# A head's running maxima by a broadcast load instead of two products, half query products, and another order of the first loads

**Profiler page.** The page is one execution under the profiler, slowest core; times in us unless marked ns, Lnnn a source line. Parts: engine busy times, 40 slices in busy tenths (PEclk is TensorE's granted clock), DMA queues, the critical chain, the costliest instruction groups (busy, mean ns, idle before and its releaser), DMA issues.

```text
span 3698.3 us, 58900 instructions
## 1 busy us (share of the span) xinstructions
PE 3518.3 (95%) x20872; PEld 3087.6 (83%) x20872; DVE 2823.9 (76%) x3747; ACT 1175.1 (32%) x1917; POOL 1154.9 (31%) x1002
## 2 busy tenths in 40 slices
PE   7999999999997999997899999999999999999997
PEld 3688888888885774456899999999999999999995
DVE  2555665665666115989799999999999999999998
ACT  1222312322322212118533333333333333333331
POOL 1344444444441633111222222222222222222231
PEclk9999999999998999999999999999999999999999
DMA  9433333333334522315899999999999999999995
GB/s 376 165 126 122 122 119 129 120 117 122 124 125 145 198 96 102 105 66 174 308 373 379 369 368 380 367 377 369 374 373 368 377 370 373 374 366 377 371 371 231
DMA packets 229403, 949.44 MB, mean 257 GB/s; under 512 B 21883, under 2 KB 63451, under 8 KB 153955
## 3 DMA queue, kind: packets, MB, share of 16 engines
q1 hardware_dynamic: 171730, 541.85, 39.6%
q0 software_dynamic: 55296, 402.68, 28.5%
q10 hardware_dynamic: 2320, 4.23, 0.3%
HBM read 913.93 MB, written 33.62 MB: 256 GB/s over the span
## 4 chain that ended last, share of the span: by engine, by line
DVEq 20%; DVE 18%; issue 6%; ACT 5%; PE 2%; DMA 1%; ACTq 0%; SPq 0%
DVEq L2147 19%; DVE Ub L2145 6%; DVE acc_r L2156 3%; ACT UH L1286 3%; DVE UL L1291 2%; DVE acc_x L2156 2%; DVE VL L1311 1%; DVE acc_d L2140 1%; DVE GB L2102 1%; ACT AHa L2040 1%; DMA VR<-peer_vt 1%; PE PS L1973 1%; PE PS L1974 1%; PE PS L1975 0%; ACT coef L2046 0%
## 5 line engine op out<-in xcount | busy, mean ns | idle before, releaser
L1974 PE MATMUL PS<-AL,VH 128*128 128x320 f32 x2048 | 637.9, 311 | 0.0
L1319 PE MATMUL PS<-xl,UH 128*128 128x320 f32 x2016 | 622.9, 309 | 0.0
L1320 PE MATMUL PS<-xh,UL 128*128 128x320 f32 x2016 | 622.9, 309 | 0.0
L1318 PE MATMUL PS<-xh,UH 128*128 128x320 f32 x2016 | 622.4, 309 | 0.0
L395 PE MATMUL PS<-hH,WH 128*128 128x512 f32 (+1 forms) x1312 | 479.3, 365 | 2.1 <-POOL WL L844 1.1
L396 PE MATMUL PS<-hL,WH 128*128 128x512 f32 (+1 forms) x1312 | 461.1, 351 | 0.0
L397 PE MATMUL PS<-hH,WL 128*128 128x512 f32 (+1 forms) x1312 | 460.9, 351 | 0.0
L1926 POOL DMA_INDIRECT Vb<-peer_v,stage x192 | 212.2, 1105 | 753.4 <-DVE acc_r L2156 504.6
L1926 POOL DMA_INDIRECT Ub<-peer_u,stage x192 | 228.1, 1188 | 597.7 <-DVE Ub L2145 560.5
L1974 PEld LDWEIGHTS PS<-AL,VH 128*128 128x128 f32 x2048 | 387.8, 189 | 0.2 <-issue 0.2
L1973 PE MATMUL PS<-AHa,VH 128*128 128x320 f32 x1024 | 325.3, 318 | 63.2 <-DVE AL L2106 28.1
(11 more groups left out here) (349 smaller groups left out, 7211.5 us busy)
## 6 DMA issues: line engine op xcount, KB each, us to landing
VR<-peer_vt SPq DMA_DIRECT2D x256, 512.0 KB, 7.2
UR<-peer_ut SPq DMA_DIRECT2D x126, 1024.0 KB, 8.0
AW<-wada SPq DMA_DIRECT2D x128, 512.0 KB, 3.5
WR<-wseq SPq DMA_DIRECT2D x224, 256.0 KB, 2.6
wr<-wmod SPq DMA_DIRECT2D x32, 1024.0 KB, 10.1
gates_dram<-GS SPq DMA_DIRECT2D x10, 2048.0 KB, 8.9
GB<-gates_dram SPq DMA_DIRECT2D x31, 640.0 KB, 9.8
oR<-wout SPq DMA_DIRECT2D x32, 512.0 KB, 3.3
```

Source lines behind the costliest of these rows:

```text
L1318: pe.matmul(dst, high[:, j % 2, k, :], xh[:, k, :], start=(k == 0), stop=False)
L1319: pe.matmul(dst, high[:, j % 2, k, :], xl[:, k, :], start=False, stop=False)
L1320: last = pe.matmul(dst, low[:, j % 2, k, :], xh[:, k, :], start=False, stop=(k == KT - 1))
L1974: pe.matmul(low, VH[:, slot, j, cols], AL[:, :, b, :], start=False, stop=False)
```

**Timings so far.**

- time, median of 3 runs: 3701.11 us (3700.55 to 3704.01)
- the profiled execution: 3700.03 us
- its span in the trace: 3698.3 us
- mean granted TensorE clock: 0.984
- TensorE busy: 3518.3 us (95%)
- VectorE busy: 2823.9 us (76%)
- ScalarE busy: 1175.1 us (32%)
- GpSimd busy: 1154.9 us (31%)
- HBM read, written: 913.93 MB, 33.62 MB

**Computes.**

```python
def mlstm_chunkwise(q, k, v, i_pre, logf, state):
    ...
        inter = bcum + m_st[..., None]
        m_row = jnp.maximum(inter, jnp.max(log_d, axis=-1))
        dmat = jnp.exp(log_d - m_row[..., None])
        g_in = jnp.exp(inter - m_row)
    ...

def peer_ffn(h, lp):
    ...
    q = (h @ lp['peer_wq']).reshape(b, t, PEER_HEADS, PEER_DQ)
    keys = lp['peer_keys']
    s1 = jnp.einsum('bthd,hkd->bthk', q[..., :half], keys[0]).astype(jnp.float32)
    s2 = jnp.einsum('bthd,hkd->bthk', q[..., half:], keys[1]).astype(jnp.float32)
    v1, i1 = lax.top_k(s1, PEER_TOPK)
    v2, i2 = lax.top_k(s2, PEER_TOPK)
    ...

def trunk_layer(x, xc, c, c_ctx, lp, row, col, lam_init, need_ctx_out):
    sh1, sc1, g1, sh2, sc2, g2 = jnp.split((jax.nn.silu(c) @ lp['w_ada'] + lp['b_ada'])[:, None, :], 6, axis=-1)
    ...
    y, yc = token_mixer(modulate(x, sh1, sc1), modulate(xc, csh1, csc1), lp, row, col, lam_init, need_ctx_out)
    ...
```

**Change tried.** The running maxima of all heads are written once to DRAM (`max_dram`), and each head's row is loaded back, broadcast to 128 partitions, into an SBUF tile `MB` by a DMA that ScalarE issues after the last decay of the head before; ScalarE's exponentials read `MB` in place of PSUM, and the two products, `selH` and `onesH` are gone. `Mrow` now lies over `hn`.

In the first stage the first quarter of the input is loaded behind the weight units 4 to 7 in place of ahead of them, and the small vectors count on the other quarter's semaphore.

Behind the output projection the transposes go to banks 2 to 5 in place of 0 to 3. The first two query products are made in halves of 256 tokens: the first half of query 0 stands between the transposes of row tiles 2 and 3, that of query 1 behind those of row tile 3, then come the second halves of both.

```diff
@@ -116,6 +116,7 @@
         mix_dram = nc.dram_tensor("mix_dram", (D, SEQ), f32, kind="Internal").ap()
+        max_dram = nc.dram_tensor("max_dram", (H, 2 * SEQ), f32, kind="Internal").ap()
         vec_dram = nc.dram_tensor("vec_dram", (4, D), f32, kind="Internal").ap()
@@ -124,7 +125,6 @@
         m0b = sb("m0b", [P, 2, H], ctx=phase_a)
-        Mrow = sb("Mrow", [GR, SEQ], ctx=phase_a)
         picks = sb("picks", [P, 32], ctx=phase_a)
@@ -212,9 +212,8 @@
             kw = sb("kw", [P, 2, CT, HD], ctx=phase_a)
-            onesH = sb("onesH", [GR, P], ctx=phase_a)
             C0 = sb("C0", [P, 2, HD + 1], ctx=phase_a)
-            selH = sb("selH", [GR, P], ctx=phase_a)
+            MB = sb("MB", [P, 2, SEQ], ctx=phase_a)
             G = sb_at("G", [P, 2, SEQ], ctx=phase_a)
@@ -239,7 +238,8 @@
             rawdq = sb("rawdq", [P, SEQ], ctx=phase_a)
-            hn = sb("hn", [P, LT, HD], ctx=phase_a)
+            hn = sb_at("hn", [P, LT, HD], ctx=phase_a)
+            Mrow = over("Mrow", "hn", [GR, SEQ])
             acc = sb_at("acc", [P, 2, CHUNK], ctx=phase_a)
@@ -315,17 +315,18 @@
                         unit(n)
-                    sp.dma_start(bc[:], bcol).then_inc(s_x[0], 16)
-                    sp.dma_start(gb[:], gbias).then_inc(s_x[0], 16)
-                    sp.dma_start(gains[:], gcol).then_inc(s_x[0], 16)
-                    sp.dma_start(lam4[:].rearrange("p a d -> p (a d)"), lamv.partition_broadcast(P)).then_inc(s_x[0], 16)
-                    sp.dma_start(wg[:].rearrange("p k g -> p (k g)"), wgate).then_inc(s_x[0], 16)
-                    inputs(0)
+                    sp.dma_start(bc[:], bcol).then_inc(s_x[1], 16)
+                    sp.dma_start(gb[:], gbias).then_inc(s_x[1], 16)
+                    sp.dma_start(gains[:], gcol).then_inc(s_x[1], 16)
+                    sp.dma_start(lam4[:].rearrange("p a d -> p (a d)"), lamv.partition_broadcast(P)).then_inc(s_x[1], 16)
+                    sp.dma_start(wg[:].rearrange("p k g -> p (k g)"), wgate).then_inc(s_x[1], 16)
                     FIRST = (TILE["mq"], TILE["mk"], TILE["mo"])
...
                         unit(n)
-                        if n % 8 == 3:
+                        if n == 7:
+                            inputs(0)
+                        if n > 4 and n % 8 == 3:
                             inputs(n // 8)
@@ -423,11 +424,8 @@
                             for t in range(CT):
-                                pe.matmul(PS[:, 5, 256 * d:256 * d + HD + 1], kw[:, d, t, :], vaug[:, LT + t, 0:HD + 1],
-                                          start=(t == 0), stop=(t == CT - 1))
-                        for d in range(2):
-                            r = slice(32 * d, 32 * d + H)
-                            last = pe.matmul(B(3 + d), selH[r, :], Mrow[r, :], start=True, stop=True)
+                                last = pe.matmul(PS[:, 5, 256 * d:256 * d + HD + 1], kw[:, d, t, :], vaug[:, LT + t, 0:HD + 1],
+                                                 start=(t == 0), stop=(t == CT - 1))
                         last.then_inc(pe_m2, 1)
@@ -687,16 +685,20 @@
                         act.activation(C0[:], PS[:, 5, :].rearrange("p (d c) -> p d c", d=2)[:, :, 0:HD + 1], ACT.Copy)
+                        act.wait_ge(s_small, 64 + 16 * h + 16)
                         for d in range(2):
-                            last = act.activation(G[:, d, :], PS[:, 3 + d, :], ACT.Exp, scale=-1.0, bias=m0b[:, d, bass.ds(h, 1)])
+                            last = act.activation(G[:, d, :], MB[:, d, :], ACT.Exp, scale=-1.0, bias=m0b[:, d, bass.ds(h, 1)])
                         last.then_inc(act_g, 1)
+
+                    def max_rows(h):
+                        act.dma_start(MB[:].rearrange("p d t -> p (d t)"), max_dram[bass.ds(h, 1), :].partition_broadcast(P)).then_inc(s_small, 16)
...
                             l0, l1 = spans(d, t)
-                            last = act.activation(DM[:, t % 2, d, l0:l1], PS[:, 3 + d, l0:l1], ACT.Exp, scale=-1.0,
+                            last = act.activation(DM[:, t % 2, d, l0:l1], MB[:, d, l0:l1], ACT.Exp, scale=-1.0,
                                                   bias=colv[:, d * LT + t, bass.ds(h, 1)])
@@ -755,6 +757,9 @@
                         decay(h, 1); keep_dk(h); decay(h, 2); decay(h, 3)
+                        if not (isinstance(h, int) and h == H - 1):
+                            act.wait_ge(act_d, 4 * h + 4)
+                            max_rows(h + 1)
                         keep_dv(h); rms(0, dve_ss, h + 1, act_rs)
@@ -812,7 +817,13 @@
                     act.activation(gE[:], gA[:], ACT.Exp).then_inc(s_ex, 1)
-                    keep_mv(0, 16); silu_k(0); silu_q(0); keep_v(0)
+                    act.wait_ge(s_dm, 1)
+                    for d in range(2):
+                        act.dma_start(max_dram[:, d * SEQ:(d + 1) * SEQ], Mrow[32 * d:32 * d + H, :]).then_inc(s_small, 16)
+                    keep_mv(0, 16)
+                    act.wait_ge(s_small, 64)
+                    max_rows(0)
+                    silu_k(0); silu_q(0); keep_v(0)
                     with act.Fori(0, H - 1) as h:
@@ -906,7 +917,6 @@
-                        dve.tensor_scalar(selH[:], onesH[:], picks[0:GR, bass.ds(h, 1)], None, ALU.mult)
                         dve.wait_ge(pe_m1, h + 1)
@@ -1075,7 +1085,7 @@
                         dve.drain().then_inc(s_aused, 1)
-                    dve.wait_ge(s_x[0], 16 * 6)
+                    dve.wait_ge(s_x[1], 16 * 5)
                     dve.tensor_tensor(lamp[:], lam4[:, 0:4:2, :], lam4[:, 1:4:2, :], ALU.mult)
@@ -1093,7 +1103,7 @@
                         dve.drain()
-                        dve.wait_ge(s_x[q % 2], 16 * (q // 2) + (16 if q % 2 else 16 * 6))
+                        dve.wait_ge(s_x[q % 2], 16 * (q // 2) + (16 * 6 if q % 2 else 16))
                         for k in range(QK * q, QK * q + QK):
@@ -1113,7 +1123,6 @@
                     dve.memset(vaug[:, :, HD:HD + 2], 1.0)
-                    dve.memset(onesH[:], 1.0)
                     dve.memset(ones1[:], 1.0)
@@ -1471,21 +1480,35 @@
                     pe.transpose(PS[:, 3, 0:6 * KT], rowR[:], ident[0:6 * REST, 0:6 * REST]).then_inc(s_arow, 1)
+                    def first_queries(j, i):
+                        pe.wait_ge(s_wq[j], 16)
+                        for k in range(KT):
+                            last = pe.matmul(PS[:, j, i * SEQ // 2:(i + 1) * SEQ // 2], wqb[:, j, k, :], h2T[:, k, i * SEQ // 2:(i + 1) * SEQ // 2],
+                                             start=(k == 0), stop=(k == KT - 1))
+                        return last
+
                     for t in range(LT):
...
                         for q in range(4):
-                            if t == 0 and q == 3:
+                            if t == 0 and q == 1:
                                 pe.wait_ge(s_hTev, 1)
+                            elif t == 0 and q == 3:
+                                pe.wait_ge(s_stat, 2)
                             elif t == 3 and q >= 2:
...
                                 k = 4 * q + i
-                                last = pe.transpose(PS[:, q, i * P:(i + 1) * P], x1[:, t, k * P:(k + 1) * P], ident)
+                                last = pe.transpose(PS[:, 2 + q, i * P:(i + 1) * P], x1[:, t, k * P:(k + 1) * P], ident)
                             last.then_inc(s_hTpe, 1)
+                        if t >= 2:
+                            pe.wait_ge(s_hTev, 1 + 8)
+                            first_queries(t - 2, 0)
                     pe.wait_ge(s_hTev, 1 + 12)
                     pe.wait_ge(s_cev, OUT_CHUNKS + 1 + 4)
+                    for j in range(2):
+                        first_queries(j, 1).then_inc(s_qpe, 1)
@@ -1514,9 +1537,9 @@
-                    queries(0, 0)
                     pe.wait_ge(s_keys, 16)
-                    with pe.Fori(0, PH - 1) as m:
+                    key_scores(0, 0); queries(1, 0); key_scores(0, 1)
+                    with pe.Fori(1, PH - 1) as m:
                         queries(m, 1); key_scores(m, 0); queries(m + 1, 0); key_scores(m, 1)
@@ -1580,7 +1603,7 @@
                                 k = 4 * q + i
-                                last = act.activation(h2T[:, k, t * P:(t + 1) * P], PS[:, q, i * P:(i + 1) * P], ACT.Identity,
+                                last = act.activation(h2T[:, k, t * P:(t + 1) * P], PS[:, 2 + q, i * P:(i + 1) * P], ACT.Identity,
                                                       scale=aff[:, 0, k:k + 1], bias=aff[:, 1, k:k + 1])
@@ -1726,7 +1749,7 @@
                                 k = 4 * q + i
-                                last = dve.tensor_scalar(h2T[:, k, t * P:(t + 1) * P], PS[:, q, i * P:(i + 1) * P], aff[:, 0, k:k + 1],
+                                last = dve.tensor_scalar(h2T[:, k, t * P:(t + 1) * P], PS[:, 2 + q, i * P:(i + 1) * P], aff[:, 0, k:k + 1],
                                                          aff[:, 1, k:k + 1], ALU.mult, ALU.add)
```

**Forecast.** The prediction took TensorE to bound the kernel through the heads. Products 8.5 us, half queries 2 us and load order 0.5 us summed to 11 us less: 3690 us, range 3683 to 3698 us.

**Effect.** The kernel needs nearly the same time, 0.46% less.

| | before | after |
|---|---|---|
| time, median of 5 runs each | 3701.11 us (3699.28 to 3704.07) | 3683.93 us (3681.87 to 3689.09) |
| the profiled execution, its span | 3700.03, 3698.3 us | 3689.09, 3687.4 us |
| mean granted TensorE clock | 0.984 | 0.981 |
| TensorE busy | 3518.3 us | 3511.8 us |

The ratio is 0.9954 (95% interval 0.9943 to 0.9965): 17.2 us less by the medians, 13 to 21 us by the interval. The profiled execution of the change is the slowest of its five.

A forecast was written before the change was run, and what follows sets the result against it.

The forecast's parts named there:

- the two spreading products of each head: In each head: taking them out frees TensorE for 1.06 us, about 8.5 us for eight heads.
- the heads are bound by TensorE: Heads, 165 to 1110 us: TensorE busy 942.65 of 945 us, so work it no longer does shortens the span one for one.
- The feared wait on VectorE: Heads, in the slower case of about 3708 us: shorter heads only meet a VectorE wait the products had hidden.
- The replacement: Heads: a 512 KB broadcast a head, issued by ScalarE, has most of a head's time to land; charged nothing.
- The half query products: Behind the output projection: key scores at about 1435.5 us instead of 1437.60, gain about 2 us, mostly idle time.
- 1.93 us wait ahead of the first query: Behind the output projection: TensorE's idle time before the first query product, most of the 2 us gain.
- a first half of 14 us in place of 7: First half query product, slower case of about 3708 us: low clock around the transposes doubles it; slower had chance 0.04.
- The feared delay by ScalarE's wait for the second tile's statistics: Behind the output projection, slower case of about 3708 us: turned rows come 2 us later.
- The load order: First stage: chunk 1's weights come ahead of the first input quarter, same bytes up to chunk 2; gain about 0.5 us.

The follow-up runs named there:

- second comparison: The changed kernel run again without edit, beside the kernel before on one chip: 3687.12 us (5 runs), ratio 0.9956 (0.9942 to 0.9970).

**Why the prediction came out as it did.**

The prediction was 3690 us, 11 us less than before, within 3683 to 3698 us; measured were 3683.93 us, 17.2 us less (a second comparison gave 15.4). Direction and main cause were right, the size was too small in two terms and too large in one.

**The main cause is TensorE's time for the two spreading products of each head.** The prediction read that the heads are bound by TensorE (942.65 us busy of 945) and that what leaves it shortens the span one for one. That held: the undisturbed head went from 132.62 to 131.34 us. With two products of the same form put back into the changed kernel, their result read by nobody, the head was 132.62 us again and the whole kernel 10.0 us slower. In the undisturbed heads of either length TensorE shows no wait, so it is its own time that counts, and not ScalarE's wait for the products, which came back with them. With the maxima sent by DMA and nothing else changed, the kernel took 12.3 us less than before (8 to 16 us by its interval). The products are thus 10.2 of the 15 to 17 us. The feared wait on VectorE, which the products had hidden, is small: at most 0.4 us in any head in the two traces of the changed kernel.

**Its size was put at 8.5 us and is 10.2 us.** The prediction refused the recorded durations: 32 passes of 0.64 us are 20 us, and only half of that was ever won. The trace shows why: in every head the passes start in pairs, in the third at 448.083 and 448.090 us and again at 448.616 and 448.623 us, one pass of each product. The two products, which read partitions 0 to 7 and 32 to 39, run side by side, and their records count the same time twice. The prediction took the distance of two starts in place of the records, from the first pass of the spreading products to the next projection product, 1.06 us. That leaves out the stretch ahead of the first pass. The state products, whose place did not change, show it. TensorE's timeline in the third head of the kernel before (start us, duration us), where they began at 447.10 us:

```profile
448.08 1.13 PE L430 MATMUL PS<-Mrow,selH 8*128 8x512 f32 x4
449.14 0.50 PE L395 MATMUL PS<-hH,WH 128*128 128x512 f32 x1
```

And in the changed kernel, where they began at 447.73 us:

```profile
448.54 0.48 PE L396 MATMUL PS<-hH,WH 128*128 128x512 f32 x1
```

The first spreading pass came 0.98 us behind them, but a projection product in its place comes after 0.81 us. So the pair cost 1.06 and another 0.17 us, and the period says 1.28. The step that failed is the choice of the first mark; the right one is the last thing that stands before and after alike.

The few rows of such a product save next to nothing in its weight load: 182 ns with 8 rows, against 190 ns for the 128 rows of a query product, both for 128 columns. The Trainium skill says in "TensorE: Matmul & The Clock Gate", section "LDWEIGHTS (loading the stationary operand)", that the load's time goes by the columns and not by the depth of the contraction; the trace agrees.

**The replacement was charged nothing, and costs nothing that shows.** The heads' DMA share went from 0.37 to 0.38, and ScalarE, which reads the broadcast rows, is never seen to wait for their landing; with the dead products in place the head is at 132.62 us to the hundredth, as it was when ScalarE read PSUM. ScalarE's first exponentials grew from 1.26 to 1.33 us for two, off the path.

**The half query products were put at 2 us and give 3 to 7 us.** From the end of the output projection to the first key scores it takes 50.8 to 51.2 us with halves in four traces, 54.4 and 57.4 us with whole queries in two; the kernel with the halves alone took 5.3 us less than before (1.5 to 8). The prediction named the 1.93 us wait ahead of the first query and expected 7 us for the first half, 3 to 4 for the last transposes and 21 for the other three halves. Measured in the changed kernel were 8.61, 1.75 and 20.72 us, 31.1 in all for the 32 expected. What it missed is the clock. While TensorE only turned rows, in short pieces with waits between, 0.50 was granted; filled with a half query product it got full clock before the last transposes. In the old order the clock could stay low into the whole query products: in the kernel with the maxima alone it was 0.50 for their first 6.1 us, and they took 30.76 us and not 27.70. So part of the gain depends on where the clock stands in the execution that is looked at, and one trace of the kernel before cannot show it all. The prediction had the low clock only as a reason to end slower, a first half of 14 us in place of 7. That came true in small: the clock was 0.50 for the first 3.4 us of that half, and it took 8.6 us. What the clock gave back behind it was more. The feared delay by ScalarE's wait for the second tile's statistics did not come either: ScalarE began to keep the turned rows 7.8 us behind the end of the output projection in both kernels (1383.18 to 1390.99 before, 1372.78 to 1380.58 after).

**The load order was put at 0.5 us and shows no gain.** TensorE's timeline of the first stage, kernel before and changed kernel: the chunk that waits for weight units, the columns of the first input quarter, the next chunk.

```profile
23.47 4.53 PE L568 MATMUL PS<-wr,silc 128*2 128x512 f32 x16 [7.28 <-DMA wr<-wmod]
33.41 1.95 PE L577 MATMUL PS<-picks,R 66*128 66x2 f32 x16 [0.68 <-ACT R L801]
36.13 5.02 PE L568 MATMUL PS<-wr,silc 128*2 128x512 f32 x16 [0.77 <-DMA wr<-wmod]
```

```profile
20.69 6.76 PE L566 MATMUL PS<-wr,silc 128*2 128x512 f32 x24 [3.80 <-DMA wr<-wmod]
30.62 1.95 PE L575 MATMUL PS<-picks,R 66*128 66x2 f32 x16 [0.68 <-ACT R L806]
37.03 5.16 PE L566 MATMUL PS<-wr,silc 128*2 128x512 f32 x16 [4.46 <-DMA wr<-wmod]
```

The chunk and the columns come 2.8 us earlier, and then TensorE waits 4.46 us for weights, and the next chunk begins 0.9 us later than before. The stage's last step, the placing of the gates, begins at 127.5, 127.2 and 125.1 us in three traces with the old order and at 127.9, 126.2 and 127.1 in three with the new one. The order was not run alone. On one chip the two other parts, each alone, took 12.3 and 5.3 us off, 17.6 together, and the whole change 15.4, so within the noise nothing is left for the order; a part of a microsecond either way stays open.

**The sum.** 10.2 us for the products, 3 to 7 for the halves and about nothing for the order are 13 to 17 us, which is what the two comparisons measured (17.2 and 15.4 us). The spans of the two first traces differ by only 10.9 us, because the long last part took 1908.3 us in that trace of the kernel before and 1910.6 to 1910.9 us in five others, among them that of the maxima alone, which is changed nowhere behind the heads.

**What to carry to other kernels.**

To price a piece of work on a full TensorE, measure from a mark ahead of it that stays to a mark behind it that stays, and compare with the same two marks where the piece is absent; neither the sum of recorded durations (20 us here, where two products ran side by side) nor the distance from the piece's own first start (8.5 us) gives what it costs (10.2 us). The period of a loop, read where no wait disturbs it, gives it to a few hundredths of a microsecond even where the times of whole runs differ by 7 us. Work moved into a stretch of short pieces and waits may bring the clock back as well as fill the wait; read the granted clock on both sides.

**What was not expected of the hardware.**

- While TensorE turned rows in the changed kernel, in pieces of 1.1 to 2.3 us with waits of 0.3 to 0.8 us between, it is recorded as busy for 10.38 of the 13 us from 1380 to 1393 us, and yet the granted clock stood at 0.50 in all of them; with unbroken work from 1392.89 us on it was 1.00 by 1398 us.
- In the last head VectorE's step that joins the two weight parts takes 1.02 us, as in the other heads (median of 30), and 1.63 us where a copy of GpSimd's has begun ahead of it. The kernel before, all engines of that moment:

```profile
1172.05 1.37 POOL L876 CAST mixH<-mixT 128x1024 fp32r<-128x1024 f32 x1 [40.32 <-DMA mixT<-mix_dram]
1172.60 1.63 DVE L997 SCALAR_TENSOR_TENSOR Wt<-DM,rz,Wt 128x768 f32<-128x768 f32 x1
```

  The Trainium skill says in "SBUF — State Buffer", section "SBUF: two separate sides", that a VectorE operation with two inputs from SBUF and a GpSimd operation that reads SBUF take a shared pair of ports in turns, each for its whole length; this row agrees with it. So do the last heads of all six traces: where GpSimd's copy began first (eight times) VectorE's step took 1.63 us; where the step began first (four times) it kept its 1.02 us, and the copy took 1.5 to 1.8 us, where one alone takes 1.04. These meetings do not set the length of the last head by themselves: with one of them it was 90.5 to 94.1 us, with two 94.0 and 95.1. No run here takes the copies away, and what makes that length vary stays open.
